# Moving the score and soft steps of tile 1's stick heads several gather turns later in every engine's order

## The chip, the cores and the metric

The kernel runs on one core of a Trainium2 chip, in float32. The metric is the device time of one execution in microseconds (us). A core has five engines with an in-order program each: TensorE (matmul; PE in the rows, its weight loads PEld), VectorE (DVE), ScalarE (ACT), GpSimd (POOL), SyncE (SP). They meet through semaphores only. POOL and SP issue the transfers of the 16 DMA engines here: POOL the gathers of expert rows, SP the weight tiles.

## What is computed

Two transformer blocks over 256 tokens of width 1024. The first has two kinds of attention and then an expert layer (PEER) whose rows are gathered. Cut to what matters here:

```python
def stick_breaking_attention(q, k, v):          # 8 heads of 64
    for blk in range(S // Q_BLOCK):             # Q_BLOCK = 128: tile 0, tile 1
        z = jnp.einsum('bqhd,bkhd->bhqk', qb, kb) * scale
        log_1m_beta = jnp.where(mask, jax.nn.log_sigmoid(-z), 0.0)
        after = lax.cumsum(log_1m_beta, axis=3, reverse=True) - log_1m_beta
        a = jnp.where(mask, jnp.exp(jax.nn.log_sigmoid(z) + after), 0.0)
        outs.append(jnp.einsum('bhqk,bkhd->bqhd', a, vb))

def peer_ffn(h, w_pq, peer_keys, peer_u, peer_v):
    # 8 heads, top 16 of 128 x 128 experts for each token and head
    u = jnp.take(peer_u, ec, axis=0)
    act = jax.nn.gelu(jnp.einsum('cd,ckd->ck', xc, u))
    vv = jnp.take(peer_v, ec, axis=0)
    return jnp.einsum('ck,ckd->cd', gc * act, vv)
```

The dilated attention has 12 heads in three groups with strides 1, 4 and 16 and a softmax over each. Its result and that of the stick heads are gated, multiplied by w_out and added to x. The second block (a spatial mixer, attention, a feed-forward layer and a gated embedding) follows on the result.

## The kernel before

The 256 tokens are two tiles of 128 tokens. Tile 0 goes through attention first, and its expert layer begins at once; tile 1's attention is spread over the time in which tile 0's rows are gathered, since the rows take long to come in.

**Gather turns.** There are 256 turns n, 128 for each tile. In turn n POOL gathers one row of 2048 floats (up and down weights of an expert, 8 KB) for each of 128 tokens (L1289). VectorE takes the dot product with the up row (`dot`, L2181), and, for every two turns, the arguments of the gelu (`activate`, L2199 to L2202). ScalarE takes the tanh (`gelu_tanh`, L1417), VectorE the weight (`weigh`, L2209), ScalarE makes a diagonal matrix of it (`diagonal`, L1425), and TensorE multiplies it with the down row into banks T0 and T1 (`accumulate`, L757 to L760), two turns behind (LAG = 2).

**Slots.** There are nine row slots until gather 61. Gather n waits until the accumulation of the row that its slot held is done (`row_taken`): for gathers 8 to 15 that is accumulation n - 8, for gather 16 a slot that held other tiles, from gather 17 on accumulation n - 9. Weight tiles go through a ring of 13 slots, loaded by SP in the order of FIRST, each when TensorE has used the tile before it.

**Order.** Each engine's order is written out by hand. In turn n, ahead of the turn's own steps, each engine calls `beside(phase, k)` with phase = n // 16 - 1 and k = n % 16, so (-1, 6) is turn 6, (0, 1) is turn 17 and (1, 10) is turn 42. The list there says which step of tile 1's attention comes in. In the same turns stand tile 1's gates (`tile_gate`, k = 1, 4, 9, 12, L659; copies in k = 2, 5, 10, 13, L1441), the queries two or three phases ahead (`query`, k = 5, 7, L718), their key scores (`scores`, k = 10, L726, bank OT) and VectorE's routing (`route_half`, `route_best`, `route_index`; the candidates begin at L2118).

**Stick heads of tile 1**, for pair g = 0 and then g = 1: TensorE's `stick_scores1` (L557, banks S0 and S1); ScalarE's `stick_old` (L1337) and VectorE's `stick_mask1` (L1967) take the scores out; ScalarE's `stick_soft1` does Abs (L1343), Exp (L1345) and Ln (L1347) on 1024 columns, with a table load before Ln and another before the next tanh; VectorE's `stick_soft1` (L1975); TensorE's `stick_sums1` (L564 to L566); VectorE's `stick_less1` (L1980, L1982); ScalarE's `stick_prob1` (L1352); TensorE's `stick_out1` (L578, bank OT, which needs the values lsvA and lsvB) and ScalarE's `stick_take` (L1331). **Dilated heads**, for (i, h): `dil_scores1` (L623), `dil_mask1`, `dil_expo`, `dil_inverse`, `dil_scale`, `dil_turn1` (L633, banks SA and S0), its copy `turned1` (L1309) and, for each i, `dil_out1` (bank OT) and `dil_take`.

**Just before turn 0**, TensorE does the first key scores, `stick_scores1(0)`, the values ldvA (L512), the turning of hT's rows (`turn_rows`, L706), the queries of head 1 and their scores, and the values lsvA and lsvB (L512). hT's last four blocks come from VectorE (L2287).

Of the kernel before, what the change touches and what calls it, by code (L numbers as in the profile page):

```python
# [200 lines left out]
def build(nc, A, K, out):  # L201

    with ExitStack() as ctx:
# [256 lines left out]
        def _(pe):  # L460
# [410 lines left out]
            pe.wait_ge(key_in, 16)  # L871
            for half in range(2):
                half_scores(half)
            stick_scores1(0)
            values(("ldvA", 1), 1, [("ldv", j) for j in range(4)])
            for half in range(2):
                turn_rows(0, half, f"T{half}")
# [8 lines left out]
            def beside(phase, k):  # L886

                at = (phase, k)
                if at == (-1, 3):
                    stick_sums1(0)  # L890
                elif at == (-1, 8):
                    stick_out1(0)
                    stick_scores1(1)
                elif at == (-1, 13):
                    stick_sums1(1)
                elif at == (0, 4):
                    stick_out1(1)
                    dil_scores1(0, 0)
                elif at == (0, 11):
                    dil_turn1(0, 0)  # L900
                    dil_scores1(0, 1)
                elif at == (1, 3):
                    dil_turn1(0, 1)
                    dil_scores1(1, 0)
                elif at == (1, 8):
                    dil_out1(0)
                elif at == (1, 12):
                    dil_turn1(1, 0)
                    dil_scores1(1, 1)
                elif at == (2, 4):  # L910
                    dil_turn1(1, 1)
                elif at == (2, 10):
                    dil_out1(1)
                elif phase == 3 and k % 2 == 0:
                    branches(1, k // 2)
                elif phase == 4 and k % 2 == 0:
                    out1(1, k // 2)
                elif at == (4, 15):
                    tile_norm("SA", ("norm2", 1), 1)
                elif at in ((5, 9), (5, 11)):  # L920
                    turn_rows(1, (k - 9) // 2, ("SA", "S0")[(k - 9) // 2])
                elif at in ((5, 13), (5, 14)):
                    turn_x(0, k - 13)
                elif at in ((6, 2), (6, 3)):
                    turn_x(1, k - 2)
                elif at in ((6, 8), (6, 9)):
                    spread_gt2(k - 8)
                elif at in ((6, 11), (6, 13)):
                    for half in range(2):
                        spread_row((k - 11) // 2, 0, half)  # L930
                if phase < 3 and k in (1, 4, 9, 12):
                    tile_gate(1, late_gates(phase)[(1, 4, 9, 12).index(k)])
                if phase + 3 < NU:
# [368 lines left out]
        def _(act):  # L1302
# [31 lines left out]
            def stick_old(g):  # L1334

                act.wait_ge(*produced(("score1k0", g)))
                F(zm[:, 0, :], ps["S0"], ACT.Copy, scale=SCALE).then_inc(free["S0"], 1)  # L1337
# [11 lines left out]
            def stick_prob1(g):  # L1349

                act.wait_ge(stick_d, 2 + g + 1)
                F(ez, zm, ACT.Exp).then_inc(stick_p, 1)  # L1352
# [181 lines left out]
            shift_spread(1)  # L1534
            shift_scores(1)
            tile_root(("norm2", 0), 0)
            stick_old(0)
            tile_shift(0)
            copy(("ldvA", 1), vd[:, 1, 0:512], 512)
            for half in range(2):  # L1540
# [2 lines left out]
            for half in range(2):  # L1543
                query_take(1, half)
            score_take(1)
            stick_soft1(0)

            def beside(phase, k):

                at = (phase, k)  # L1550
                if at == (-1, 1):
                    copy(("lsvA", 1), vs[:, 1, 0:SBW // 2], SBW // 2)
                elif at == (-1, 4):
                    copy(("lsvB", 1), vs[:, 1, SBW // 2:SBW], SBW // 2)
                elif at == (-1, 6):
                    stick_prob1(0)
                elif at == (-1, 9):
                    stick_take(("stick1", 0), slice(0, HD), 1)
                    stick_old(1)
                elif at == (-1, 11):  # L1560
                    stick_soft1(1)
                elif at == (0, 1):
                    stick_prob1(1)
                elif at == (0, 5):
                    stick_take(("stick1", 1), slice(HD, P), 1)
                elif at == (0, 8):
                    dil_expo(1, 0, 0)
                elif at == (0, 9):
                    dil_scale(1, 0, 0)
                elif at == (0, 12):  # L1570
                    turned1(0, 0)
                elif at == (0, 14):
                    dil_expo(1, 0, 1)
                elif at == (0, 15):
                    dil_scale(1, 0, 1)
                elif at == (1, 4):
                    turned1(0, 1)
                elif at == (1, 6):
                    dil_expo(1, 1, 0)
                elif at == (1, 7):  # L1580
                    dil_scale(1, 1, 0)
                elif at == (1, 9):
                    dil_take(1, 0)
                elif at == (1, 13):
                    turned1(1, 0)
                elif at == (1, 15):
                    dil_expo(1, 1, 1)
                elif at == (2, 1):
                    dil_scale(1, 1, 1)
                elif at == (2, 5):  # L1590
                    turned1(1, 1)
                elif at == (2, 11):
                    dil_take(1, 1)
                elif phase == 4 and k % 2 == 1:
                    act.wait_ge(x_out1, KC + k // 2 + 1)
                    tile_squares(1, k // 2)
                elif at == (5, 0):
                    tile_root(("norm2", 1), 1)
                elif at == (5, 1):
                    tile_shift(1)  # L1600
                elif at in ((5, 10), (5, 12)):
                    half = (k - 10) // 2
                    copy(("rows", 1, half), h_rows[1][:, half * 512:(half + 1) * 512], 512)
                elif at in ((5, 14), (5, 15)):
                    copy(("xrows", 0, k - 14), x_tok[:, 0, (k - 14) * 512:(k - 13) * 512], 512)
                elif at in ((6, 3), (6, 4)):
                    copy(("xrows", 1, k - 3), x_tok[:, 1, (k - 3) * 512:(k - 2) * 512], 512)
                elif at == (6, 6):
                    for c in range(KC):
                        m = F(gt2_diag[:, c, :], ident[:, :], ACT.Copy, scale=mod[5][:, c:c + 1])  # L1610
                    m.then_inc(diag2_ready, 1)
                elif at in ((6, 9), (6, 10)):
                    copy(("gt2", k - 9), gt2_row[:, (k - 9) * 512:(k - 8) * 512], 512)
                elif at in ((6, 12), (6, 14)):
                    row_take((k - 12) // 2, 0)
                if phase < 3 and k in (2, 5, 10, 13):
                    name = late_gates(phase)[(2, 5, 10, 13).index(k)]
                    gate_tile(1, ("lga", "lgb").index(name[0]), name[1], name)
                if phase + 3 < NU:
                    if k in (6, 8):  # L1620
                        query_take(phase + 3, (k - 6) // 2)
                    elif k == 11:
                        score_take(phase + 3)
# [283 lines left out]
        def _(dve):  # L1907
# [379 lines left out]
                V.tensor_scalar(hT[:, c, tile_tok(0)], squares[:, c, :], mod[3][:, c:c + 1], None, ALU.add).then_inc(h_high, 1)  # L2287
            next8(best[:, 0, :], pos, cand.rearrange("p a b -> p (a b)"), cand_w)
            route_index(0, 8, TOPK)
            stick_mask1(0)  # L2290
            gate_norm(0)

            def beside(phase, k):

                at = (phase, k)
                if at == (-1, 2):
                    stick_soft1(0)
                elif at == (-1, 5):
                    stick_less1(0)
                elif at == (-1, 9):  # L2300
                    stick_mask1(1)
                elif at == (-1, 12):
                    stick_soft1(1)
                elif at == (0, 0):
                    stick_less1(1)
                elif at == (0, 6):
                    dil_mask1(0, 0)
                elif at == (0, 9):
                    dil_inverse(1, 0, 0)
                elif at == (0, 13):  # L2310
                    dil_mask1(0, 1)
                elif at == (0, 15):
                    dil_inverse(1, 0, 1)
                elif at == (1, 5):
                    dil_mask1(1, 0)
                elif at == (1, 7):
                    dil_inverse(1, 1, 0)
                elif at == (1, 14):
                    dil_mask1(1, 1)
                elif at == (2, 1):  # L2320
                    dil_inverse(1, 1, 1)
# [492 lines left out]
```

## Time and profile before

| | |
|---|---|
| median of 3 runs | 1377.2 us |
| lowest, highest | 1374.71, 1377.25 us |
| the profiled execution, its own time | 1375.88 us |
| its span, first to last instruction | 1374.1 us |
| mean granted TensorE clock | 0.963 of full speed |
| busy: PE, DVE, ACT, POOL | 87%, 53%, 24%, 22% of the span |
| DMA | 517.51 MB, mean 377 GB/s |

The profile is one execution recorded by the hardware. Busy time is time in instructions; what releases a waiting instruction is inferred from the semaphores. A share of busy time is a mean over stages with different limits, so the stages are read one by one, in windows. DMA is the mean busy share of the 16 DMA engines in a window, GB/s what they moved. PEclk is the granted TensorE clock: 1.00 is 2.4 GHz, 0.50 is 1.2 GHz.

### The profile page before, as it was taken

To read this page: it belongs to the slowest core of one execution; us is meant where nothing else is said; L and a number is where in the kernel's file an instruction comes from. 1 tells how busy PE (TensorE), PEld (TensorE's weight loads), DVE (VectorE), ACT (ScalarE), POOL (GpSimd) and SP (SyncE) were. 2 spreads that over 40 slices of the span, in tenths; PEclk is the share of its full clock that TensorE was granted. 3 is DMA by queue.
4 is the path that set the end of the run, shared out by engine and by line. 5 is a ranking of instruction groups with operands and counts; after the bars stand their busy time and mean duration, and the time that the engine had idled before them with its cause. 6 is when DMAs were issued, how large, how long until landed. Compare 5 with 4: busy or idle time off the path is not lost.

```text
span 1374.1 us, 17081 instructions
## 1 busy us (share of the span) xinstructions
PE 1199.9 (87%) x6004; PEld 615.1 (45%) x6004; DVE 735.0 (53%) x2087; ACT 334.5 (24%) x914; POOL 304.4 (22%) x271
## 2 busy tenths in 40 slices
PE   5999998978867866779898989899877999999998
PEld 4788975535534531223333333333222344544444
DVE  6456467967776776886556565554644332310002
ACT  2412134222211231333222211211110243311102
POOL 0000013434333343343232322222233100000000
PEclk9999999989898998789999999999999999999999
DMA  9999989999999999999999999999999899778882
GB/s 370 405 363 395 384 328 370 419 419 418 417 417 418 412 407 419 409 367 415 416 417 416 415 412 416 401 417 411 417 417 417 313 411 363 224 265 285 291 302 87
DMA packets 106557, 517.51 MB, mean 377 GB/s; under 512 B 12133, under 2 KB 12901, under 8 KB 73194
## 3 DMA queue, kind: packets, MB, share of 16 engines
q0 software_dynamic: 41088, 285.23, 51.0%
q1 hardware_dynamic: 63364, 227.25, 43.6%
q10 hardware_dynamic: 2022, 3.95, 0.8%
q8 instruction: 49, 0.80, 0.2%
q14 instruction: 34, 0.28, 0.1%
HBM read 513.76 MB, written 1.05 MB: 375 GB/s over the span
## 4 chain that ended last, share of the span: by engine, by line
PE 54%; DMA 32%; DVE 8%; ACT 3%; issue 2%; SPq 1%; POOL 0%; ACTq 0%; DVEq 0%
PE ps_M L968 28%; DMA ring<-in_w_second 15%; DMA ring<-in_peer_uv,arena 12%; PE ps_T L757 8%; PE ps_M L489 3%; DMA ring<-in_w_pq 2%; DMA arena<-in_w_ada 2%; PE ps_M L512 2%; PE ps_M L659 2%; DVE ring L2181 2%; PE ps_M L682 2%; PE ps_OT L956 1%; PE ps_M L718 1%; DVE arena L2181 1%; DVE arena L1918 1%
## 5 line engine op out<-in xcount | busy, mean ns | idle before, releaser
L968 PE MATMUL ps_M<-ring,arena 128*128 128x512 f32 x1072 | 499.0, 604 | 36.2 <-DMA ring<-in_w_second 35.3
L968 PEld LDWEIGHTS ps_M<-ring,arena 128*128 128x128 f32 x1072 | 190.7, 190 | 300.2 <-issue 242.3
L1289 POOL DMA_INDIRECT ring<-in_peer_uv,arena x137 | 160.3, 1170 | 336.0 <-PE ps_T L760 317.9
L757 PE MATMUL ps_T<-ring,arena 64*64 64x512 f32 x274 | 159.5, 671 | 58.0 <-ACT arena L1425 58.0
L1289 POOL DMA_INDIRECT arena<-in_peer_uv,arena x105 | 121.4, 1156 | 234.6 <-PE ps_T L760 221.1
L758 PE MATMUL ps_T<-ring,arena 64*64 64x512 f32 x274 | 159.5, 671 | 0.0
L759 PE MATMUL ps_T<-ring,arena 64*64 64x512 f32 x274 | 159.5, 671 | 0.0
L760 PE MATMUL ps_T<-ring,arena 64*64 64x512 f32 x274 | 159.5, 671 | 0.0
L757 PE MATMUL ps_T<-arena 64*64 64x512 f32 x210 | 115.7, 635 | 22.1 <-ACT arena L1425 22.0
L1417 ACT ACTIVATE arena<-arena 128x2 f32<-128x2 f32 x128 | 25.8, 201 | 393.3 <-DVE arena L2201 389.9
L2181 DVE SCALAR_TENSOR_TENSOR ring<-ring,merged 128x1024 f32<-128x1024 f32 x73 | 88.8, 1220 | 53.1 <-DMA ring<-in_peer_uv,arena 52.8
L760 PE MATMUL ps_T<-arena 64*64 64x512 f32 x210 | 115.8, 635 | 0.0
L759 PE MATMUL ps_T<-arena 64*64 64x512 f32 x210 | 115.8, 635 | 0.0
L758 PE MATMUL ps_T<-arena 64*64 64x512 f32 x210 | 115.7, 635 | 0.0
L2181 DVE SCALAR_TENSOR_TENSOR ring<-ring,arena 128x1024 f32<-128x1024 f32 x64 | 77.9, 1220 | 35.2 <-DMA ring<-in_peer_uv,arena 32.7
L757 PEld LDWEIGHTS ps_T<-ring,arena 64*64 64x64 f32 x274 | 29.3, 141 | 142.9 <-ACT arena L1425 92.3
L2181 DVE SCALAR_TENSOR_TENSOR arena<-arena,merged 128x1024 f32<-128x1024 f32 x55 | 67.1, 1222 | 34.7 <-DMA arena<-in_peer_uv,arena 34.7
L1425 ACT ACTIVATE arena<-ident,arena 128x64 f32<-128x64 f32 x256 | 80.8, 340 | 19.8 <-DVE arena L2209 16.9
L2181 DVE SCALAR_TENSOR_TENSOR arena<-arena 128x1024 f32<-128x1024 f32 x50 | 60.8, 1220 | 19.7 <-DMA arena<-in_peer_uv,arena 16.1
L659 PEld LDWEIGHTS ps_M<-hT,ring 128*128 128x128 f32 x512 | 62.9, 203 | 13.2 <-issue 13.1
L659 PE MATMUL ps_M<-hT,ring 128*128 128x128 f32 x512 | 66.4, 290 | 0.0
L2209 DVE SCALAR_TENSOR_TENSOR arena<-arena 128x2 f32<-128x2 f32 x128 | 20.5, 160 | 79.1 <-ACT arena L1417 77.4
(349 smaller groups left out, 1727.3 us busy)
## 6 DMA issues: line engine op xcount, KB each, us to landing
ring<-in_w_second SPq DMA_DIRECT2D x274, 512.0 KB, 4.7
ring<-in_w_in SPq DMA_DIRECT2D x66, 512.0 KB, 13.1
arena<-in_w_ada POOLq DMA_DIRECT2D x8, 2048.0 KB, 16.2
ring<-in_w_pq SPq DMA_DIRECT2D x28, 512.0 KB, 5.3
arena<-in_w_ada SPq DMA_DIRECT2D x16, 512.0 KB, 15.1
ring<-in_w_out SPq DMA_DIRECT2D x16, 512.0 KB, 5.5
ring<-in_w_br SPq DMA_DIRECT2D x16, 384.0 KB, 9.4
ring<-in_peer_uv,arena POOLq DMA_INDIRECT x137
```

Source lines behind the costliest of these rows:

```text
L489: m = mm(bank[:, 0:T], w[:, c, :], hT[:, c, :], start=c == 0, stop=c == KC - 1)
L512: m = mm(bank[:, 0:n * P], hT[:, c, tile_tok(tt)], slots(lo, n)[:, :, c, :], start=c == 0, stop=c == KC - 1)
L659: m = mm(bank[:, 0:P], w[:, c, :], hT[:, c, tile_tok(t)], start=c == 0, stop=c == KC - 1)
L682: m = mm(bank[:, 0:P], w[:, c, :], tile_merged[:, c, :], start=c == 0, stop=c == KC - 1)
L757: mm(ps["T0"][low, :], d[low, :], row[low, 0:512], start=first, stop=last)
L758: mm(ps["T1"][low, :], d[high, :], row[high, 512:1024], start=first, stop=last)
L759: top = mm(ps["T0"][high, :], d[low, :], row[low, 512:1024], start=first, stop=last)
L760: bottom = mm(ps["T1"][high, :], d[high, :], row[high, 0:512], start=first, stop=last)
L968: m = mm(bank, left[c], w[:, c, :], start=first and c == 0, stop=last and c == 1)
L1289: pool.indirect_dma_start(row_slots[s], None, A["peer_uv"], bass.IndirectOffsetOnAxis(ap=expert[:, u % 3, k:k + 1], axis=0))\
L1425: F(dg[:, n % 16, :], twice, ACT.Copy, scale=wgt[:, u % 2, k:k + 1]).then_inc(diag_ready, 1)
L2181: V.scalar_tensor_tensor(up_row(n), up_row(n), 1.0, h_rows[u // NH], ALU.mult, ALU.mult, accum_out=act_x[:, u % 2, k:k + 1]).then_inc(dott ...
```

## The change

No instruction is added or removed. Steps move within the orders of TensorE, ScalarE and VectorE. POOL's and SP's orders stay.

| step | engine | before | after |
|---|---|---|---|
| scores, pair 0 | TensorE | before ldvA | turn 3 |
| sums 0 / output 0 and scores 1 / sums 1 / output 1 | TensorE | 3 / 8 / 13 / 20 | 9 / 14 / 19 / 24 |
| copy 0 / soft block 0 / exponential 0 | ScalarE | before turn 0 / before turn 0 / 6 | 4 / 6 / 12 |
| take 0 and copy 1 / soft block 1 / exponential 1 / take 1 | ScalarE | 9 / 11 / 17 / 21 | 15 / 17 / 22 / 25 |
| mask 0 / soft 0 / less 0 | VectorE | before turn 0 / 2 / 5 | 5 / 8 / 11 |
| mask 1 / soft 1 / less 1 | VectorE | 9 / 12 / 16 | 15 / 18 / 21 |
| dilated steps | all three | turns 20 to 47 | turns 24 to 48, by 1 to 4 turns |

The diff, cut (the rest of the dilated steps moves likewise):

```diff
@@ TensorE
             for half in range(2):
                 half_scores(half)
-            stick_scores1(0)
             values(("ldvA", 1), 1, [("ldv", j) for j in range(4)])
...
                 if at == (-1, 3):
+                    stick_scores1(0)
+                elif at == (-1, 9):
                     stick_sums1(0)
-                elif at == (-1, 8):
+                elif at == (-1, 14):
                     stick_out1(0)
                     stick_scores1(1)
-                elif at == (-1, 13):
+                elif at == (0, 3):
                     stick_sums1(1)
-                elif at == (0, 4):
+                elif at == (0, 8):
                     stick_out1(1)
                     dil_scores1(0, 0)
-                elif at == (0, 11):
+                elif at == (0, 14):
                     dil_turn1(0, 0)
                     dil_scores1(0, 1)
-                elif at == (1, 3):
+                elif at == (1, 5):
                     dil_turn1(0, 1)
                     dil_scores1(1, 0)
-                elif at == (1, 8):
+                elif at == (1, 10):
                     dil_out1(0)
-                elif at == (1, 12):
+                elif at == (1, 13):
                     dil_turn1(1, 0)
                     dil_scores1(1, 1)
@@ ScalarE
             tile_root(("norm2", 0), 0)
-            stick_old(0)
             tile_shift(0)
...
             score_take(1)
-            stick_soft1(0)
...
                 elif at == (-1, 4):
                     copy(("lsvB", 1), vs[:, 1, SBW // 2:SBW], SBW // 2)
+                    stick_old(0)
                 elif at == (-1, 6):
+                    stick_soft1(0)
+                elif at == (-1, 12):
                     stick_prob1(0)
-                elif at == (-1, 9):
+                elif at == (-1, 15):
                     stick_take(("stick1", 0), slice(0, HD), 1)
                     stick_old(1)
-                elif at == (-1, 11):
+                elif at == (0, 1):
                     stick_soft1(1)
-                elif at == (0, 1):
+                elif at == (0, 6):
                     stick_prob1(1)
-                elif at == (0, 5):
+                elif at == (0, 9):
                     stick_take(("stick1", 1), slice(HD, P), 1)
...
-                elif at == (1, 9):
+                elif at == (1, 11):
                     dil_take(1, 0)
@@ VectorE
             route_index(0, 8, TOPK)
-            stick_mask1(0)
             gate_norm(0)
...
-                if at == (-1, 2):
+                if at == (-1, 5):
+                    stick_mask1(0)
+                elif at == (-1, 8):
                     stick_soft1(0)
-                elif at == (-1, 5):
+                elif at == (-1, 11):
                     stick_less1(0)
-                elif at == (-1, 9):
+                elif at == (-1, 15):
                     stick_mask1(1)
-                elif at == (-1, 12):
+                elif at == (0, 2):
                     stick_soft1(1)
-                elif at == (0, 0):
+                elif at == (0, 5):
                     stick_less1(1)
```

## Rows read from the trace of the kernel before

**Rows 1.** Windows, all engines: us, each engine's busy us, PEclk, DMA share, GB/s

```profile
500.00:600.00 100.00, 66.95 (x386) 24.16 (x378) 74.09 (x224) 27.45 (x88) 40.93 (x34) 0.82 0.99 401
1100.00:1200.00 100.00, 99.80 (x387) 48.59 (x386) 30.77 (x55) 38.76 (x82) 0.00 (x0) 1.00 0.90 333
```

**Rows 2.** Windows of 5 us in the first turns, all engines

```profile
215.00:220.00 5.00, 5.00 (x41) 3.16 (x40) 4.73 (x15) 0.51 (x2) 1.45 (x2) 1.00 0.96 323
...
235.00:240.00 5.00, 2.08 (x19) 0.88 (x20) 1.68 (x7) 4.92 (x7) 3.65 (x3) 1.00 0.95 358
240.00:245.00 5.00, 5.00 (x32) 3.33 (x24) 3.83 (x9) 2.15 (x7) 0.94 (x1) 0.66 1.01 417
```

**Rows 3.** Timeline of POOL: start, us, engine, line, operation, count, [idle before <-releaser]

```profile
235.32 1.77 POOL L1289 DMA_INDIRECT ring<-in_peer_uv,arena  x1 [1.34 <-PE ps_T L760]
```

**Rows 4.** The chain that ended last, in order of time: start, us, what

```profile
221.64 0.94 ACT arena L1352
...
264.11 17.41 DMA ring<-in_peer_uv,arena
```

**Rows 5.** Timeline of TensorE, 185 to 212 us

```profile
185.90 1.16 PE L557 MATMUL ps_S<-arena 64*128 64x128 f32 x8
187.54 1.16 PE L557 MATMUL ps_S<-arena 64*128 64x128 f32 x8 [0.48 <-DVE arena L2076]
...
201.64 7.07 PE L512 MATMUL ps_M<-ring,hT 128*128 128x256 f32 x32
...
211.30 0.61 PE L757 MATMUL ps_T<-merged,arena 64*64 64x512 f32 x1 [0.81 <-ACT arena L1425]
```

**Rows 6.** Timeline of VectorE, 195 to 217 us

```profile
195.73 0.87 DVE L2287 TENSOR_SCALAR hT<-tmp,modT 128x128 f32<-128x128 f32 x4
...
200.63 0.68 DVE L1967 SCALAR_TENSOR_TENSOR arena<-ps_S,arena 128x512 f32<-128x512 f32 x1
...
216.99 0.18 DVE L2118 CAST arena<-arena 128x32 f32<-128x32 uint32 x1
```

**Rows 7.** Timeline of ScalarE, 202 to 222 us

```profile
202.12 1.05 ACT L1343 ACTIVATE arena<-arena 128x1024 f32<-128x1024 f32 x1
...
204.28 1.28 ACT L1347 ACT_TABLE_LOAD   x1
205.57 1.15 ACT L1347 ACTIVATE arena<-arena,ones 128x1024 f32<-128x1024 f32 x1
...
221.44 0.20 ACT L1417 ACTIVATE arena<-arena 128x2 f32<-128x2 f32 x1 [2.72 <-DVE arena L2201]
```

**Rows 8.** Timeline of TensorE, 212 to 240 us

```profile
212.32 1.12 PE L564 MATMUL ps_SA<-arena 128*128 128x512 f32 x2
...
223.04 0.64 PE L757 MATMUL ps_T<-tmp,arena 64*64 64x512 f32 x1 [0.85 <-ACT arena L1425]
...
227.06 1.96 PE L578 MATMUL ps_OT<-arena 128*64 128x128 f32 x16
228.95 2.05 PE L557 MATMUL ps_S<-arena 64*128 64x128 f32 x16
...
233.93 0.64 PE L757 MATMUL ps_T<-ring,arena 64*64 64x512 f32 x1
...
239.60 0.64 PE L757 MATMUL ps_T<-ring,arena 64*64 64x512 f32 x1 [2.92 <-ACT arena L1425]
```

**Rows 9.** Timeline of TensorE, from 284 us

```profile
284.22 2.93 PE L623 MATMUL ps_S<-arena 64*128 64x256 f32 x6 [4.35 <-ACT arena L1309]
...
306.96 2.92 PE L623 MATMUL ps_S<-arena 64*128 64x256 f32 x6 [2.97 <-ACT arena L1309]
...
396.15 0.64 PE L757 MATMUL ps_T<-arena 64*64 64x512 f32 x1 [2.39 <-ACT arena L1425]
```

**Rows 10.** Windows of 1 us behind two waits of TensorE, all engines

```profile
242.00:243.00 1.00, 1.00 (x7) 1.00 (x6) 1.00 (x2) 0.00 (x0) 0.00 (x0) 0.50 0.98 410
...
290.00:291.00 1.00, 1.00 (x6) 1.00 (x6) 0.24 (x3) 0.00 (x0) 0.62 (x1) 0.50 1.00 418
```

More of the change, by code:

```diff
@@ L1554, in beside @@
                     copy(("lsvB", 1), vs[:, 1, SBW // 2:SBW], SBW // 2)
+                    stick_old(0)
                 elif at == (-1, 6):
+                    stick_soft1(0)
+                elif at == (-1, 12):
                     stick_prob1(0)
-                elif at == (-1, 9):
+                elif at == (-1, 15):
                     stick_take(("stick1", 0), slice(0, HD), 1)
                     stick_old(1)
-                elif at == (-1, 11):
+                elif at == (0, 1):
                     stick_soft1(1)
-                elif at == (0, 1):
+                elif at == (0, 6):
                     stick_prob1(1)
-                elif at == (0, 5):
+                elif at == (0, 9):
                     stick_take(("stick1", 1), slice(HD, P), 1)
-                elif at == (0, 8):
+                elif at == (0, 11):
                     dil_expo(1, 0, 0)
-                elif at == (0, 9):
+                elif at == (0, 12):
                     dil_scale(1, 0, 0)
-                elif at == (0, 12):
+                elif at == (0, 15):
                     turned1(0, 0)
-                elif at == (0, 14):
+                elif at == (1, 1):
                     dil_expo(1, 0, 1)
-                elif at == (0, 15):
+                elif at == (1, 2):
                     dil_scale(1, 0, 1)
-                elif at == (1, 4):
+                elif at == (1, 6):
                     turned1(0, 1)
-                elif at == (1, 6):
+                elif at == (1, 8):
                     dil_expo(1, 1, 0)
-                elif at == (1, 7):
+                elif at == (1, 9):
                     dil_scale(1, 1, 0)
-                elif at == (1, 9):
+                elif at == (1, 11):
                     dil_take(1, 0)
-                elif at == (1, 13):
+                elif at == (1, 14):
                     turned1(1, 0)
-                elif at == (1, 15):
+                elif at == (2, 0):
                     dil_expo(1, 1, 1)
@@ L2295, in beside @@
                 at = (phase, k)
-                if at == (-1, 2):
+                if at == (-1, 5):
+                    stick_mask1(0)
+                elif at == (-1, 8):
                     stick_soft1(0)
-                elif at == (-1, 5):
+                elif at == (-1, 11):
                     stick_less1(0)
-                elif at == (-1, 9):
+                elif at == (-1, 15):
                     stick_mask1(1)
-                elif at == (-1, 12):
+                elif at == (0, 2):
                     stick_soft1(1)
-                elif at == (0, 0):
+                elif at == (0, 5):
                     stick_less1(1)
-                elif at == (0, 6):
+                elif at == (0, 10):
                     dil_mask1(0, 0)
-                elif at == (0, 9):
+                elif at == (0, 12):
                     dil_inverse(1, 0, 0)
-                elif at == (0, 13):
+                elif at == (1, 0):
                     dil_mask1(0, 1)
-                elif at == (0, 15):
+                elif at == (1, 2):
                     dil_inverse(1, 0, 1)
-                elif at == (1, 5):
+                elif at == (1, 7):
                     dil_mask1(1, 0)
-                elif at == (1, 7):
+                elif at == (1, 9):
                     dil_inverse(1, 1, 0)
-                elif at == (1, 14):
+                elif at == (1, 15):
                     dil_mask1(1, 1)
```

## The prediction

> **What bounds the kernel now.** I read the windows first, in stages, for the DMA column. From 240 us on the 16 DMA engines are busy all the time and move 417 GB/s [rows 2]; over 500 to 600 us it is still 401 GB/s at a share of 0.99, with TensorE busy for 67 us of 100 and VectorE for 74; from 1100 us TensorE is the bound and DMA has room [rows 1]. What lies between is paid by the byte: a stall of an engine there costs nothing as long as gathers are queued. In the chain, the gather issued at 264.11 takes 17.41 us to land [rows 4]; one gather is 128 rows of 8 KB, 1.05 MB, 2.5 us at 417 GB/s, so seven stand in the queue. Sixteen turns carry 16 of them, four gate tiles and two query tiles of 512 KB, 19.9 MB, 3.0 us a turn.
>
> The change touches the stretch from 186 us to about 345 us (the opening and turns 0 to 48). So I looked for where DMA is not full in it: windows of 5 us show 323 GB/s at 215, still 358 before 240, and 417 from 240 us on [rows 2]. There a gather goes out only when TensorE has used up the row that sits in its slot. Gathers 8 to 15 take the slots of the first eight rows and wait for accumulations 0 to 7: eight such waits for ps_T in the gather timeline, of which the last is gather 15 at 235.32 [rows 3]. It is the last one before DMA stays full: the window from 235 to 240 still lacks, the next does not. So the question for every step is: does it move gather 15? After that everything is a queue, and the whole rest of the kernel, the TensorE-bound end too, shifts with it.
>
> **The change part by part.**
>
> *Opening (186 to 211 us).* Removed from TensorE before the values of ldvA: two groups of score matmuls, 1.16 us each, and a wait of 0.48 us between them [rows 5]. The ldvA values could start 2.7 us earlier (at 185.9, where the first group starts now) and end at 193.0. But the turning of the rows behind them needs the blocks of hT, whose last four VectorE writes from 195.73 to 196.6 [rows 6], and nothing ahead of that on VectorE changes. So TensorE waits some 2.5 us, and q1, the scores and both lsv groups begin only 0.3 us earlier. Gathers 2 to 4 come up to 1.4 us earlier, into a DMA that is short of gathers later anyway: nothing. VectorE is rid of the mask (0.68 us) [rows 6]; ScalarE of a copy and of the block of two activations over 1024 columns, a table load and Ln, 202.12 to 206.72, 4.6 us [rows 7]. What hides these now is TensorE's own 7.07 us of lsv values and the gate group behind them, until 210.5, which the first accumulation needs to be past [rows 5]. Only 0.81 us of wait stands before that [rows 5], and it stays, since the gate's copy on ScalarE comes ahead of the diagonal. So the first accumulation comes at 211.0 in place of 211.30: **-0.3 us**.
>
> *TensorE's work between accumulations 0 and 7.* Now it takes 233.93 - 211.30 = 22.6 us, with 0.85 us idle [rows 5, 8]. In it stand the sums of pair 0 (three groups of two like that at 212.32, 2.8 us in all), the output of pair 0 (1.9) and the scores of pair 1 (2.0) [rows 8]. Afterwards: scores of pair 0, 2.0, and sums, 2.8. The output is gone from it, so 22.6 - 0.85 - 1.9 = 19.9 us of matmuls. Were nothing waited for, accumulation 7 would come at 211.0 + 19.9 = 230.9, and gather 15, which follows its start by 235.32 - 233.93 = 1.4 [rows 3, 8], at 232.3.
>
> *ScalarE's block in turn 6.* Here the block loses its cover. It now stands behind the tanh of turn 5, and behind it in ScalarE's order are a copy of q2 and diagonal 4, for which accumulation 4 waits. When does it begin? VectorE's mask of pair 0 in turn 5 must wait for accumulation 0 (1.0, from 211.30 to 212.32 [rows 5, 8]) and the scores (2.0): 211.0 + 1.0 + 2.0 = 214.0. Then 0.7 of mask, and the candidates begin at 214.8 in place of 216.99 [rows 6], 2.2 us earlier. The tanh of turn 5, now at 221.44 [rows 7], comes at 219.2, and the block begins at 219.4 and ends at 224.0. From the end of today's activation in that place, 222.58 [rows 4], over the copy and the diagonal to accumulation 4 at 223.04 [rows 8] it is 0.45: accumulation 4 at 224.45. TensorE is through with accumulation 3 at 221.1 (now 223.04 - 0.85, less 0.3, less the 0.8 by which scores are shorter than sums). It stands still for **3.4 us**. Diagonals 6 and 7 come late too (a table load of 1.28 before the next tanh [rows 7]), for which I allow 0.3. So accumulation 7 comes at 230.9 + 3.4 + 0.3 = 234.6 and gather 15 at 236.0: **+0.7 us**.
>
> *The clock behind this wait.* I read it in windows of 1 us. After 4.35 us without a matmul, at 284.22, the granted clock is at 0.50 (1.2 GHz) up to 292.2. After the 2.92 us before 239.60 it is there from 241.4 to 244.7, after the 2.97 us before 306.96 until 312.1; one window of each of the first two stands in rows 10. After 2.39 us, at 396.15, the matmul takes 0.64 us, as at the full 2.4 GHz [rows 8 to 10]. At half clock, half of the busy time is lost: 8.0/2 = 4.0, 3.3/2 = 1.6 and 5.2/2 = 2.6 us. The 3.4 us of idle time will be followed by a low stretch, filled with matmuls that gather 15 waits for. I take the middle price, **+2.6 us**, since 3.4 lies nearer to 2.97 than to 4.35; bounds 0 and 4.0. The 2.5 us of idle time before 195.5 is nearer to the 2.39 than to the 2.92: 0, at most 1.6.
>
> The Trainium skill ("TensorE: Matmul & The Clock Gate", section "HAM oscillation — how this bites in real kernels") says the same of waits: the array falls back to half rate in a long one and starts the next group cold. That speaks against this change, and the rows above agree with it.
>
> The Trainium skill ("ScalarE: Activation LUTs", section "What ACT_TABLE_LOAD costs") adds about 1.38 us of draining to each switch of table. By it the block would cost 1.4 us more and the sum would be 4.7. The trace disagrees: the load is 1.28 long, starts at 204.28 and Ln follows at 205.57 [rows 7], so no drain of that size stands behind it.
>
> *What leaves the stretch.* Today the second block stands in turn 11: TensorE's wait of 2.92 us before 239.60 and the low clock behind it [rows 8, 10]. DMA is full there from 240 us, so taking this away gives nothing. It comes back in turn 17, at about 255 us, when gathers up to 23 are out and, at 3.0 us a turn from 240 us on, five of the rows 15 to 23 are served. Four are queued, 12 us: hidden, up to 2 us if not.
>
> *Dilated steps.* They keep their matmuls, exponentials and copies and move by one to four turns, to 260 to 345 us. All four turnings still stand one turn ahead of their copies in ScalarE's order, so today's 4.35 us wait before 284.22 [rows 9] stays, elsewhere, under a full DMA. One wait is new: in turn 42, (1, 10) in the code, the output of pair 0 and the key scores both take bank OT, so the scores wait for the copy in ScalarE's turn 43; behind them is accumulation 40. That copy comes right after diagonal 40, which this accumulation needs anyway: about 1 us, under full DMA, 0. SP's and POOL's own orders are unchanged; SP's tile loads follow TensorE's releases.
>
> **Sum:** +0.7 + 2.6 = +3.3 us. The profiled execution took 1375.88 us (span 1374.1); it lies between the lowest run, 1374.71, and the median, 1377.2. I add the sum to it: 1379.2.
>
> **Rivals.** (B) The block is exposed but the clock doesn't fall, or its low stretch is hidden by the waits for diagonals 6 and 7: +0.7, 1376.6. For it: a low stretch can be as short as 3.3 us. Against: all three waits of 2.9 us and more in these rows were followed by one. (C) Faster: ScalarE gets through the block by the time TensorE needs diagonal 4. It decides at an exposed wait of 2.7 us (3.4 less 0.7). If the wait is no longer than today's 0.85 and the clock stays up, gather 15 comes at 230.9 + 0.85 + 1.4 = 233.2, 2.1 us earlier: 1373.8. For it: the matmuls in the stretch do shrink by 1.9 us, and ScalarE is idle most of the time. Against: its 4.6 us starts only with the tanh of turn 5. (D) The second block in turn 17 drains the queue as well: +3.3 and 2 for the wait and 2 for a clock behind it, 1383.2. (E) The changed order does nothing that DMA notices (DMA short of rows for another reason): 1375.9.
>
> **How the numbers follow.** A measurement here can tell about 0.2%, 2.75 us, from no change. Chances: forecast 0.42 (from +2.2 to +4.7), B 0.25, C 0.18, D 0.08, E 0.07. Slower by over 0.2%: most of the forecast and D, 0.41. Faster by over 0.2%: the tail of C with the opening's gain, 0.12. Within it: 0.47. The range takes in C and D: 1373.3 to 1383.3. The forecast's own range is 1378.1 to 1380.6.
>
> **What would show it.** Right: an idle time of 3 to 4 us on TensorE before accumulation 4 (near 224.5 us), released by the diagonal on ScalarE; half clock behind it; gather 15 at 236 to 240 us; the DMA windows from 222 to 238 us below those of before and full after; no difference between 300 and 1080 us but a shift; no wait in turn 11. Wrong: gather 15 before 235 us (C), or DMA windows under 400 GB/s between 250 and 350 us (D), or a first accumulation that is not at about 211 us.

## The result and the profile after

| | before | after |
|---|---|---|
| median, 20 runs each | 1377.03 us | 1380.1 us |
| lowest, highest | 1373.51, 1381.64 | 1376.27, 1382.01 |
| ratio, 95% interval | | 1.002 (1.0012 to 1.0028) |
| the profiled execution, own time | 1375.88 us | 1380.59 us |
| its span | 1374.1 us | 1378.8 us |
| mean granted TensorE clock | 0.963 | 0.957 |
| DMA | 377 GB/s | 375 GB/s |

3.1 us slower by the medians, where +3.3 was forecast. As a time, 1379.2 was forecast, added up from one execution that ran 1.2 us below the median of the kernel before. The change is small but clear of no change by its interval, and a second measurement of the changed kernel gave 1.0031 (1.002 to 1.0041).

First TensorE's timeline of the changed kernel, from the turning of hT's rows to the queries of turn 7; the columns are start, duration, engine, line, operation, count and, in brackets, the idle time before it with its releaser:

```profile
195.26 1.86 PE L706 MATMUL ps_T<-ident,hT 128*128 128x128 f32 x8 [2.81 <-ACT hT L1395]
196.91 5.10 PE L718 MATMUL ps_M<-hT,arena 128*128 128x128 f32 x32
...
212.37 0.61 PE L757 MATMUL ps_T<-merged,arena 64*64 64x512 f32 x1 [0.81 <-ACT arena L1426]
...
219.39 2.05 PE L718 MATMUL ps_M<-hT,ring 128*128 128x128 f32 x16
...
225.91 0.64 PE L757 MATMUL ps_T<-tmp,arena 64*64 64x512 f32 x1 [3.45 <-ACT arena L1426]
...
226.93 3.67 PE L718 MATMUL ps_M<-hT,ring 128*128 128x128 f32 x16
```

Two waits are new. The second, 3.45 us before accumulation 4, is the forecast one (3.4), with the diagonal on ScalarE as its releaser. The first, 2.81 us ahead of the turning of hT's rows, was forecast at 2.5. Behind both the matmuls are slow: the 32 of q1 take 5.10 us, and the 16 of the queries in turn 7 take 3.67 where the same 16 took 2.05 at 219.39. Two windows of 1 us give the reason (columns as in rows 1; PEclk is the third from the end): half clock.

```profile
198.00:199.00 1.00, 1.00 (x6) 1.00 (x6) 0.93 (x5) 1.00 (x1) 0.59 (x1) 0.50 1.15 328
...
228.00:229.00 1.00, 1.00 (x7) 1.00 (x6) 1.00 (x4) 0.00 (x0) 0.24 (x1) 0.50 0.87 311
```

ScalarE's timeline shows what accumulation 4 waited for. The block starts right behind the tanh of turn 5, and the diagonals come 4.6 us later; between the end of the Exp (221.94 + 1.06) and the load, and between load and Ln, there is no gap (as in [rows 7]). The 1.38 us of draining at each switch of table that the Trainium skill ("ScalarE: Activation LUTs", section "What ACT_TABLE_LOAD costs") adds to the load does not show here either.

```profile
220.76 0.20 ACT L1418 ACTIVATE arena<-arena 128x2 f32<-128x2 f32 x1 [1.77 <-DVE arena L2203]
220.87 1.04 ACT L1344 ACTIVATE arena<-arena 128x1024 f32<-128x1024 f32 x1
221.94 1.06 ACT L1346 ACTIVATE arena<-arena 128x1024 f32<-128x1024 f32 x1
223.01 1.28 ACT L1348 ACT_TABLE_LOAD   x1
224.31 1.15 ACT L1348 ACTIVATE arena<-arena,ones 128x1024 f32<-128x1024 f32 x1
225.37 0.26 ACT L1310 ACTIVATE arena<-ps_M 128x128 f32<-128x128 f32 x1
225.52 0.57 ACT L1426 ACTIVATE arena<-ident,arena 128x64 f32<-128x64 f32 x2
```

In POOL's timeline, gather 15 comes at 238.36, 3.0 us later than in [rows 3]:

```profile
238.36 1.31 POOL L1290 DMA_INDIRECT ring<-in_peer_uv,arena  x1 [3.22 <-PE ps_T L760]
```

From 220 to 245 us the DMA windows of the changed kernel are lower than before or, from 235 to 240 us, the same (346, 347, 326, 358 and 306 GB/s against 369, 401, 392, 358 and 417); from 215 to 220 us it moved a little more, 336 against 323. First the changed kernel, then the windows of the kernel before that [rows 2] does not show:

```profile
215.00:220.00 5.00, 5.00 (x41) 3.13 (x41) 4.24 (x12) 0.93 (x4) 1.37 (x3) 1.00 0.96 336
220.00:225.00 5.00, 2.46 (x21) 1.46 (x20) 3.57 (x13) 4.18 (x5) 2.62 (x2) 1.00 0.93 346
225.00:230.00 5.00, 4.09 (x23) 3.28 (x24) 2.29 (x7) 2.58 (x6) 0.94 (x1) 0.71 0.94 347
230.00:235.00 5.00, 5.00 (x25) 2.06 (x25) 4.59 (x14) 0.95 (x4) 2.77 (x2) 0.95 0.90 326
235.00:240.00 5.00, 5.00 (x45) 2.98 (x43) 4.60 (x12) 1.78 (x6) 1.47 (x3) 1.00 0.97 358
240.00:245.00 5.00, 5.00 (x46) 3.01 (x39) 3.97 (x12) 1.92 (x8) 4.08 (x4) 1.00 0.97 306
245.00:250.00 5.00, 5.00 (x45) 3.45 (x42) 1.44 (x2) 1.42 (x3) 1.98 (x3) 1.00 0.99 412
```

```profile
220.00:225.00 5.00, 4.15 (x35) 2.33 (x34) 4.50 (x17) 1.99 (x6) 2.29 (x3) 1.00 0.98 369
225.00:230.00 5.00, 5.00 (x43) 3.90 (x43) 4.18 (x12) 1.10 (x3) 1.31 (x2) 1.00 1.01 401
230.00:235.00 5.00, 5.00 (x42) 3.13 (x41) 3.48 (x8) 2.00 (x6) 1.66 (x1) 1.00 1.00 392
```

**A measure for all runs.** Every kernel here moves the same 517.51 MB, so what counts is how much DMA time is lost. I add up, over windows from 150 us on, (418 - GB/s) / 418 times the window's length, 418 GB/s being the rate of the full windows. The sums in us, up to four points:

```
kernel             200 us  220 us  250 us  350 us   gather 15    span
before               9.5    11.8    13.6    13.5      235.32   1374.1
after                9.3    12.2    17.1    17.0      238.36   1378.8
```

Up to 200 us both lose nearly the same (9.5 and 9.3 us); between 200 and 250 us the changed kernel loses 3.7 us more than before; from 250 to 350 us both are full. The rest of the difference of spans (4.7) is another 1.3 us between 570 and 640 us, where this loss is 4.0 to 7.4 us in the twelve runs below, without order: dil_alone has 6.7 there, add17 6.0, the kernel before 4.9, fill_open 4.7. I count it as scatter between executions.

### The profile page after: what moved, and what is told of

Read it like the earlier page. It is cut to its first block, busy times and chain, and to the rows that moved or that the text cites. A ratio compares the mean times of both kernels' runs of the same rounds, so it can differ in the third digit from the quotient of the medians.

```text
span 1378.8 us, 17081 instructions
## 1 busy us (share of the span) xinstructions
PE 1205.6 (87%) x6004; PEld 620.1 (45%) x6004; DVE 734.2 (53%) x2087; ACT 334.2 (24%) x914; POOL 302.6 (22%) x271
## 2 busy tenths in 40 slices
DMA packets 106557, 517.51 MB, mean 375 GB/s; under 512 B 12133, under 2 KB 12901, under 8 KB 73194
## 4 chain that ended last, share of the span: by engine, by line
PE 54%; DMA 31%; DVE 9%; ACT 3%; issue 2%; SPq 0%; POOL 0%; ACTq 0%; DVEq 0%; POOLq 0%
PE ps_M L969 26%; DMA ring<-in_w_second 17%; DMA ring<-in_peer_uv,arena 8%; PE ps_T L757 6%; DMA arena<-in_peer_uv,arena 3%; PE ps_M L489 3%; PE ps_M L659 3%; DMA ring<-in_w_pq 2%; PE ps_M L512 2%; DVE ring L2183 2%; PE ps_M L718 2%; PE ps_M L682 1%; DVE arena L2183 1%; PE ps_M L501 1%; PE ps_T L501 1%
## 5 line engine op out<-in xcount | busy, mean ns | idle before, releaser
L2183 DVE SCALAR_TENSOR_TENSOR arena<-arena 128x1024 f32<-128x1024 f32 x50 | 61.0, 1221 | 24.1 <-DMA arena<-in_peer_uv,arena 23.6
L659 PEld LDWEIGHTS ps_M<-hT,ring 128*128 128x128 f32 x512 | 59.5, 194 | 12.3 <-issue 12.2
L659 PE MATMUL ps_M<-hT,ring 128*128 128x128 f32 x512 | 62.8, 280 | 0.0
## 6 DMA issues: line engine op xcount, KB each, us to landing
ring<-in_w_in SPq DMA_DIRECT2D x66, 512.0 KB, 11.6
```

The source lines that it names most:

```text
L659: m = mm(bank[:, 0:P], w[:, c, :], hT[:, c, tile_tok(t)], start=c == 0, stop=c == KC - 1)
L2183: V.scalar_tensor_tensor(up_row(n), up_row(n), 1.0, h_rows[u // NH], ALU.mult, ALU.mult, accum_out=act_x[:, u % 2, k:k + 1]).then_inc(dott ...
```

## Experiments

Two theories stand against each other. Mine: the cost arises before 250 us, through TensorE's two new waits and the half clock behind them. The rivals: it comes from what was moved behind turn 14 (pair 1, dilated heads), or from the waits without the clock, or not through gather 15 at all. All diffs are against the changed kernel unless said otherwise; each ratio is to executions of the kernel before that were timed beside it.

**Undoing the opening.**

```diff
                 half_scores(half)
+            stick_scores1(0)
             values(("ldvA", 1), 1, [("ldv", j) for j in range(4)])
...
+            stick_old(0)
             tile_shift(0)
...
             score_take(1)
+            stick_soft1(0)
...
+            stick_mask1(0)
             gate_norm(0)
```

(and the same four steps out of turns 3 to 6)

> The changed kernel with the opening of the kernel before: scores, copy, mask and soft block of pair 0 stand again ahead of turn 0; all that follows them stays where the change put it. My theory (the cost is ScalarE's block that lost its cover, and half clock behind the two waits): no wait over 1 us on TensorE before accumulation 4, TensorE at full clock from 195 to 235 us, 4 us less of matmuls than before between accumulations 0 and 7 (output of pair 0 and scores of pair 1 gone from there), so gather 15 at about 231.5 us against 235.3 before, and a time 3 to 4 us below the kernel before, 1373 to 1374.5 (ratio 0.9975). Rival 1 (the loss comes from what was moved behind turn 14: pair 1 and the dilated heads): it stays 2 to 4 us slower than before, 1379 to 1381. Rival 2 (gather 15 doesn't set the shift): gather 15 is early and the time is that of before.

Measured: 1375.14 us, ratio 0.9993 (0.9984 to 1.0002). Gather 15 came at 231.29, as worked out, and rival 1 falls: with pair 1 and the dilated heads still moved, nothing of the loss is left. But the gain of 3 to 4 us did not come: gather 15 is early and the time is that of before, just as rival 2 had it. So an early gather 15 does not shift the end by itself. The loss of DMA time up to 250 us is 12.9 against 13.6. Two reasons. From 210 us on it is 1.3 us, against 3.7 before: 4.0 us of gather 15 won 2.4 us, and then there was nothing more to win, since from 220 us on this kernel loses only 0.2. And the opening of this execution lost 11.6 us up to 210 against 9.9, since the clock fell inside the ldvA matmuls, 8.66 us against 7.16, without any of the new waits ahead of it (TensorE's timeline and a window of this kernel):

```profile
188.57 8.66 PE L512 MATMUL ps_M<-arena,hT 128*128 128x512 f32 x16
```

```profile
190.00:191.00 1.00, 1.00 (x2) 0.34 (x1) 0.93 (x5) 0.00 (x0) 0.80 (x1) 0.50 1.06 434
```

**Keeping the clock up, too much.** Matmuls into a free bank that nobody reads, behind ldvA, and in the second run also ahead of accumulation 4:

```diff
+            def filler(n):
+                pe.wait_ge(free["S0"], claims["S0"])
+                for _ in range(n):
+                    mm(ps["S0"], ones[:, :], keysT[:, 0:4, :], start=True, stop=True)
...
             values(("ldvA", 1), 1, [("ldv", j) for j in range(4)])
+            filler(6)
...
+                if at == (-1, 6):
+                    filler(7)
```

> The changed kernel with six matmuls of 128x512 (2.6 us) added in TensorE's gap behind the ldvA values; they write a free bank and nobody reads them. Only the clock is touched. My theory: the group of q1 takes 3.7 us in place of 5.1, accumulation 0 comes 1.1 to 1.5 us earlier (at about 211), the idle time before accumulation 4 is unchanged or a little longer (3.4 to 4 us), the time falls by 1 to 1.5 us from the changed kernel: about 1379 (ratio to before 1.001). Rival (the clock in the opening is paid by nobody, since DMA is short of gathers later anyway): time unchanged, 1380.1.

> As the last, with seven more such matmuls (3.1 us) in the gap before accumulation 4. The wait for diagonal 4 stays as it is, and only the clock behind it is kept up. My theory: query group in turn 7 takes 2.05 us in place of 3.67, accumulation 7 comes 2.5 to 3 us earlier than in the changed kernel, gather 15 at about 235.5, time about 1377.3 (ratio 1.000). Rival (the wait itself costs most, the clock little): 1378.5 to 1380.

Measured: 1380.05 us (1.0023 to 1.0049) and 1380.61 us (1.0021 to 1.0047), both misses of my own making. I took 0.44 us for such a matmul; six took 5.31 us in the timeline, 0.88 each (the rows count two instructions for one float32 matmul: x12 for six). The turning of the rows started at 198.14 instead of 195.26; 0.7 us of that is a later start of the whole opening in this execution, so the fillers ran past the gap's end by 2.2 us. The clock stayed up in q1 (3.74 us), and what that gave was spent on fillers: accumulation 0 came at 213.1. The time of the first is the 1380.1 of its rival, but since the fillers had a cost of their own, these two tell nothing for or against a theory.

**Keeping the clock up, in the gap.** The same with three in each place:

> The changed kernel with three matmuls of 128x512 behind the ldvA values and three ahead of accumulation 4. Six of them took 5.31 us in fill_open, so three take 2.65 and end inside both gaps. My theory (half clock behind both waits costs): clock 1.00 from 195 to 235 us, accumulation 0 at 211.3 to 211.7 against 212.4 in the changed kernel, the queries of turn 7 in 2.05 us against 3.67, gather 15 at about 236, the DMA engines short by 1 to 2.5 us less up to 250 us than in the changed kernel (3.5 us more than before there), time 1377.5 to 1379. Rival (the waits cost by themselves, the clock nothing): shortfall and time as in the changed kernel, 1380.

Measured: 1376.26 us, ratio 1.0001 (0.9992 to 1.0011), the whole loss gone. TensorE's timeline:

```profile
191.80 2.73 PE L704 MATMUL ps_S<-keysT,ones 128*128 128x512 f32 x6
194.77 1.55 PE L712 MATMUL ps_T<-ident,hT 128*128 128x128 f32 x8 [0.23 <-ACT hT L1404]
196.16 3.74 PE L724 MATMUL ps_M<-hT,arena 128*128 128x128 f32 x32
...
210.25 0.61 PE L763 MATMUL ps_T<-merged,arena 64*64 64x512 f32 x1 [0.81 <-ACT arena L1435]
...
220.26 2.84 PE L704 MATMUL ps_S<-keysT,ones 128*128 128x512 f32 x6
...
223.78 0.64 PE L763 MATMUL ps_T<-tmp,arena 64*64 64x512 f32 x1 [0.68 <-ACT arena L1435]
224.80 2.05 PE L724 MATMUL ps_M<-hT,ring 128*128 128x128 f32 x16
```

Accumulation 4 still waits for the block (3.5 us pass between the end of accumulation 3 and it, and 13.53 us between the starts of accumulations 0 and 4, against 13.54 in the changed kernel), but q1 and the queries run at full speed. Gather 15 is at 234.61 and the loss up to 250 us 13.5, as before. So the fillers changed the clock and not the waits, and the clock behind the waits makes the whole difference from the kernel before; the rival without the clock falls. The waits are not free for that: the matmuls that the change took out of these stretches (the scores ahead of ldvA, 1.9 us of output between accumulations 0 and 7) make up for them. The gain was larger than I expected (4 us, not 1 to 2.5).

**One swap instead.** The query copy and diagonal 4 ahead of the block, in the same turn; then also the scores of pair 0 ahead of ldvA:

```diff
-                elif at == (-1, 6):
-                    stick_soft1(0)
...
                 for r in due(n):
                     diagonal(r)
+                if n == 6:
+                    stick_soft1(0)
```

> The changed kernel with one swap in ScalarE's turn 6: the query copy and diagonal 4 first, the soft block of pair 0 behind them. The block is as long as before and in the same turn. My theory (TensorE waits for diagonal 4 behind the block): accumulation 4 at 223, no wait longer than 1.5 us and no half clock between 212 and 240 us, gather 15 at 234 to 235.5, shortfall of DMA by 250 us 2 to 3 us less than in the changed kernel, time 1377 to 1378.5. Rival (the block costs wherever it stands in these turns, since the tanh of turn 7 waits for it and with it diagonals 6 and 7): accumulation 6 and gather 15 as late as in the changed kernel, 1380.

> late_block, and TensorE's score matmuls of pair 0 back ahead of ldvA, where they fill the gap that the change opened there; their mask and copy stay in turns 4 and 5. My theory: no low clock in the opening, 2 us of matmuls less between accumulations 0 and 7, gather 15 at 231.5 to 233, shortfall by 250 us 0.5 to 1.5 us below that of before, time 1375 to 1377, as before or a little faster. It can't be 4 us faster, though gather 15 comes 3 us earlier, since before lacks only 1.8 us between 220 and 250. Rival: as late_block.

Measured: 1376.37 us, 0.9998 (0.9989 to 1.0006), and 1375.97 us, 0.9995 (0.9984 to 1.0006). With the swap alone the wait of 3.45 us becomes two shorter ones, 1.48 us before accumulation 5 and 1.00 us before accumulation 6, and the clock stays up (1.00 in the windows from 210 to 240 us; the queries of turn 7, ahead of the first, take 2.05 us). Here the longer, and gather 15:

```profile
227.06 0.64 PE L757 MATMUL ps_T<-arena 64*64 64x512 f32 x1 [1.48 <-ACT arena L1426]
```

```profile
236.12 1.89 POOL L1290 DMA_INDIRECT ring<-in_peer_uv,arena  x1 [4.29 <-PE ps_T L760]
```

Gather 15 missed its 234 to 235.5 by the low clock in the opening, which this profile still has; the time is a little below the 1377 to 1378.5 that were expected. The second kernel has neither low stretch; it lost 12.1 us up to 250, 1.5 less than before, with gather 15 at 232.12. Neither is told apart from the kernel before by its interval.

**Amplifying the block, in turn 6 and in turn 17.** Three more Abs over 1024 columns:

```diff
                 act.wait_ge(stick_z, 2 + g + 1)
+                for _ in range(3 if g == 0 else 0):      # g == 1 in add17
+                    F(ez, zm, ACT.Abs).then_inc(st.tick(), 1)
+                    own()
                 F(ez, zm, ACT.Abs).then_inc(st.tick(), 1)
```

> The changed kernel with three more Abs over 1024 columns (about 1.05 us each) ahead of pair 0's block in ScalarE's turn 6. My theory: wait before accumulation 4 grows from 3.45 to 6.6 us, gather 15 from 238.4 to about 241.5, and with DMA short there the time grows by about 3 us, to 1383. Rival (a queue hides it): under 1 us more.

> The changed kernel with three more Abs over 1024 columns in the soft block of pair 1, ScalarE's turn 17 (at about 252 us); in turn 6 the same three cost 4 to 5 us. My theory (from 245 us on gathers are queued ahead, so waits are hidden): TensorE's wait behind that block grows by about 3 us, no window from 250 to 300 us falls under 410 GB/s, time as in the changed kernel within 1 us. Rival (four rows in the queue are not enough): 2 to 4 us slower than the changed kernel, with a gap in DMA at 260 to 275 us.

Measured: in turn 6, 1384.59 us, 1.0055 (1.0042 to 1.0068), where about 1383 was expected. That is 4.3 to 4.5 us above the medians of the changed kernel (1380.24 and 1380.1), and 3.3 to 4.8 us by the ratios (1.0031 and 1.002): what was put in, 3.2 us, or a little more. The loss by 250 us is 21.4 us, 4.3 more than in the changed kernel, and gather 15 came at 243.52, not 241.5; 0.9 us of that was there at accumulation 0 (213.31), since the low clock of the opening took more in this execution (q1 5.78 us). TensorE waits 6.71 us and comes back at half clock:

```profile
230.11 1.11 PE L757 MATMUL ps_T<-tmp,arena 64*64 64x512 f32 x1 [6.71 <-ACT arena L1429]
...
232.02 3.74 PE L718 MATMUL ps_M<-hT,ring 128*128 128x128 f32 x16
```

and DMA nearly stops in the window where the changed kernel had 326 GB/s:

```profile
230.00:235.00 5.00, 4.89 (x22) 3.28 (x23) 3.06 (x9) 1.78 (x4) 1.55 (x1) 0.50 0.15 26
```

In turn 17 the same work gave 1379.46 us, 1.0023 (1.0012 to 1.0034), no more than the changed kernel's 1380.24. The wait grew from 1.66 to 4.93 us:

```profile
258.81 1.11 PE L757 MATMUL ps_T<-ring,arena 64*64 64x512 f32 x1 [4.93 <-ACT arena L1429]
```

No gap follows at once; one window, 285 to 290 us, is at 375 GB/s, which I had expected nowhere, and the loss between 280 and 300 us is 0.7 us. So the queue hides 3.2 us more there but for 0.7.

**The dilated part alone**, on the kernel before:

```diff
-                elif at == (0, 11):
+                elif at == (0, 8):
+                    dil_scores1(0, 0)
+                elif at == (0, 14):
                     dil_turn1(0, 0)
                     dil_scores1(0, 1)
-                elif at == (1, 8):
+                elif at == (1, 10):
                     dil_out1(0)
```

(and the other dilated steps as in the change)

> The kernel before with one part of the change: the dilated heads' steps of tile 1 moved back as in the changed kernel, the stick heads where they were. My theory: these steps lie under a full DMA queue, so nothing moves: gather 15 at 235 us, time within 1 us of before (ratio 0.9993 to 1.0007). Rival (bank OT in turn 42 and the moved turnings drain the queue): 2 to 3 us slower, with a window under 400 GB/s between 260 and 350 us.

Measured: 1376.83 us, 1.0009 (1.0 to 1.0018), a shade above the expected 1.0007, gather 15 at 234.93, loss up to 350 us 13.0. All windows of 20 us over the moved steps are full:

```profile
260.00:280.00 20.00, 16.59 (x127) 9.54 (x129) 16.63 (x49) 5.02 (x18) 7.74 (x7) 1.00 1.02 418
280.00:300.00 20.00, 16.23 (x100) 8.69 (x92) 13.65 (x39) 5.55 (x17) 7.70 (x7) 0.83 1.02 420
300.00:320.00 20.00, 15.53 (x86) 9.30 (x87) 16.66 (x58) 5.57 (x18) 6.23 (x5) 0.74 1.01 417
```

By the trace it costs nothing where it is. The interval allows up to 1.8 per mille, so by time alone a small part is not excluded.

**The two prices of the clock apart.**

> The changed kernel itself, unaltered, beside the next three on one chip. My theory: 3.45 us of waiting before accumulation 4, 2.8 us before the turning of the rows, half clock behind both, DMA short by 3 to 4 us more than before by 250 us, ratio 1.002 to 1.003.

> The changed kernel with the three matmuls behind ldvA alone. My theory of two separate prices of the clock: accumulation 0 about 1.4 us earlier than in the changed kernel (211 against 212.4), half clock behind accumulation 4 stays, DMA shortfall by 250 us 1 to 2 us below the changed kernel, time 1378.5 to 1379. Rival (only the low clock in turns 6 to 8 counts): no difference from the changed kernel.

> The changed kernel with the three matmuls ahead of accumulation 4 alone. My theory: low clock in the opening stays (q1 in 5.1 us), clock 1.00 behind accumulation 4 and the queries of turn 7 in 2.05 us, DMA shortfall by 250 us 1.5 to 2.5 us below the changed kernel, time 1378 to 1378.7. Rival (all of it is paid in the opening): no difference from the changed kernel.

Measured: 1380.24 (1.002 to 1.0041), 1378.31, 1.0012 (1.0003 to 1.0022), and 1377.44, 1.0007 (0.9997 to 1.0017). Each filler alone gives back a part, 1.9 us in the opening and 2.8 in turn 6 by the medians, against 3.8 for both together (1380.1 to 1376.26); both times are a little below what was expected. But the profile of fill3_turn6 can't be read as I had meant it, since the clock did not fall in its opening, though the wait was there:

```profile
195.58 1.55 PE L712 MATMUL ps_T<-ident,hT 128*128 128x128 f32 x8 [2.80 <-ACT hT L1403]
196.97 3.74 PE L724 MATMUL ps_M<-hT,arena 128*128 128x128 f32 x32
```

And in add17 it did not fall behind the wait of turn 6:

```profile
226.40 0.64 PE L757 MATMUL ps_T<-tmp,arena 64*64 64x512 f32 x1 [3.44 <-ACT arena L1429]
227.42 2.05 PE L718 MATMUL ps_M<-hT,ring 128*128 128x128 f32 x16
```

That makes of the profiles a table with all four cases (low clock behind the wait, read from the durations of q1 and of the queries in turn 7; - where the order has no such wait; the loss as above). Each line is one execution:

```
profile         opening  turn 6   gather 15   loss by 250    span
before            -        -        235.32       13.6      1374.1
after             low      low      238.36       17.1      1378.8
after_again       low      low      238.45       16.6      1378.4
fill3_opening     full     low      238.06       15.5      1377.7
add17             low      full     237.22       15.0      1376.4
fill3_turn6       full     full     235.42       13.2      1374.6
fill3             full     full     234.61       13.5      1373.9
```

With both at full clock the changed order loses what the order before loses. A low opening costs 1.1 to 1.8 us (17.1 or 16.6 against 15.5; 15.0 against 13.2 or 13.5), a low turn 6 some 1.6 to 2.3. Gather 15 tells the loss only roughly: in fill3_opening it came 2.7 us later than before and 1.9 us more were lost, in add17 1.9 and 1.4.

## Why the prediction was right, and where it was off

- **Bound.** Right: DMA is full from 250 to 350 us in every profile but that of add17 (0.5 us lost), and differences made before 250 us stay.
- **The wait.** 3.4 us forecast, 3.45 measured, on the instruction and with the releaser named.
- **Opening, -0.3 us.** Wrong. Accumulation 0 came at 212.37, not 211.0. The failed step is "the 2.5 us of idle time before 195.5 is nearer to the 2.39 than to the 2.92: 0, at most 1.6". The wait was 2.81 us, and q1 took 5.10 us against 3.74, so 1.4 on this path. Where the clock stayed up (fill3_opening) it came at 210.84. A wait at the edge of the rows' evidence should have had half its price in the sum.
- **Block without the clock, +0.7 us.** Too high: the loss with both clocks up is 13.2 to 13.5, against 13.6. Between the starts of accumulations 0 and 7, fill3 and fill3_turn6 take 22.97 us, 0.3 more than the 22.63 of before, where the working has 23.6; the 0.3 us allowed for late diagonals 6 and 7 was not needed, for TensorE waits before neither. Part of the small loss is where an execution starts: fill3's first gather went out 0.9 us earlier than that of before, but fill3_turn6's only 0.1.
- **Clock behind the block, +2.6 us.** Right in kind, a little high: 1.6 us on the queries (3.67 - 2.05), 1.6 to 2.3 in lost DMA time. Both errors cancelled against the opening's; the sum, +3.3, was nearer to the +3.1 of the medians than its terms deserved, and that nearness was luck.
- **Gather 15 as the measure.** Roughly right for losses (3.0 us later, 3.5 us more loss at 250), wrong for gains: in open_back it came 4.0 us earlier and won 2.4 us of DMA time from 210 us on, and no time that its interval shows. A gain ends where the gaps end.
- **Pair 1 in turn 17.** Right: hidden, and hidden still with 3.2 us more but for 0.7. The changed kernel waits there three times, 1.56, 1.66 and 1.00 us, and the clock does fall behind them (0.50 from 258 us on, and the matmul at 258.56 takes 1.11 us in place of 0.64), as rival D had it, but DMA stays full. TensorE waited for nothing in turn 11.
- **Dilated steps, 0.** Right by the trace. The wait for bank OT in turn 42 was 0.37 us, forecast about 1.
- **DMA full after 238 us.** Off: the window from 240 to 245 was still at 306 GB/s, since gather 15 came only at 238.36.

Rival B (no fall of the clock) is not refuted as a mechanism: single executions took it, in one of the two places. Whether it explains the spread of the timed runs of the changed kernel, 1376.27 to 1382.01 us, is open: only a profile shows the clock of a stretch. The mean clock of each whole execution is on record and does not go with its time (the fastest of the 20, 1376.27 us, has 0.956, the slowest, 1382.01, has 0.962), but 3 us at half clock change such a mean by 0.001 only.

## What to carry to other kernels

A block on one engine is free where the engine that waits for it has work of its own to do first; before moving it, find what that work is, and see whether the new place has as much. Put what others wait for (a diagonal of 0.3 us) ahead of a long block in the same turn: that alone took the changed kernel from 1380.1 to 1376.4 us here. Of a wait on TensorE count the matmuls behind it as well, and don't book a gain that is larger than the idle time of the bound resource in that stretch.

## What was not expected of the hardware

The same wait, in the same code, is followed by half clock in one execution and not in another. Of six profiles with the wait of 2.80 or 2.81 us in the opening five show it (after, after_again, late_block, add6, add17) and fill3_turn6 does not; of five with the wait of 3.44 or 3.45 us, four show it and add17 does not. In open_back the clock fell in the middle of matmuls with no wait over 0.54 us from 182.7 us on. Shorter waits differ too: the 2.39 us before 396.15 us, from which the prediction took that such a wait costs nothing, come back as 2.39 us in fill3_turn6 and 2.40 us in fill3, and there the matmuls behind them run at half clock (1.08 and 1.11 us in place of 0.64). What decides between the two is not shown here. So from one execution to the next the clock's price comes or stays away, and a single profile may show it or not.
